# A fused two-block layer on 8 cores: two output projections computed with tokens in rows and split weights

**Profiler page.** The page is one execution under the profiler, slowest core; times in us unless marked ns, Lnnn a source line. Parts: engine busy times, 40 slices in busy tenths (PEclk is TensorE's granted clock), DMA queues, the critical chain, the costliest instruction groups (busy, mean ns, idle before and its releaser), DMA issues. The chain is left out here.

```text
span 1037.5 us, 26511 instructions; the slowest of 8 cores (1022.6 to 1037.5 us)
## 1 busy us (share of the span) xinstructions
PE 875.9 (84%) x11516; PEld 832.0 (80%) x11516; DVE 541.7 (52%) x1296; ACT 288.1 (28%) x641; POOL 215.1 (21%) x227
## 2 busy tenths in 40 slices
PE   4259993858999986479999998499999889999997
PEld 2159993747999984278888898389999879899997
DVE  0756877574798786854676766612220245232201
ACT  2323344263222224533333332241001230131111
POOL 0221432100111223483466440010000010100000
PEclk9769996877999999777999999699999989989999
DMA  7033331023454430000000000799888858868850
GB/s 220 23 107 143 142 102 41 1 71 118 149 204 176 163 138 23 14 24 3 4 4 4 4 4 4 225 355 293 294 263 264 289 183 287 297 208 293 279 201 21
DMA packets 42518, 146.31 MB, mean 141 GB/s; under 512 B 4706, under 2 KB 7522, under 8 KB 41892
## 3 DMA queue, kind: packets, MB, share of 16 engines
q1 hardware_dynamic: 42404, 144.63, 41.7%
HBM read 144.08 MB, written 0.52 MB: 139 GB/s over the span
## 5 line engine op out<-in xcount | busy, mean ns | idle before, releaser
L2414 PE MATMUL be_ps<-be_x,be_raw 128*128 128x130 f32 (+2 forms) x1792 | 208.6, 280 | 7.2 <-ACT be_x L2500 7.0
L2414 PEld LDWEIGHTS be_ps<-be_x,be_raw 128*128 128x128 f32 x1792 | 207.4, 195 | 8.2 <-issue 6.7
L234 PE MATMUL gp_acc<-xn_hi,wg_high 128*128 128x390 f32 (+1 forms) x216 | 54.9, 339 | 51.9 <-PEq L250 31.9
L234 PEld LDWEIGHTS gp_acc<-xn_hi,wg_high 128*128 128x128 f32 x216 | 40.7, 209 | 54.7 <-DVE wg_low L224 32.3
L2414 PE MATMUL be_ps<-be_inner,be_raw 128*128 128x130 f32 (+1 forms) x704 | 79.0, 275 | 0.0
L2414 PEld LDWEIGHTS be_ps<-be_inner,be_raw 128*128 128x128 f32 x704 | 78.9, 191 | 0.0
L2587 DVE RECIPROCAL be_root<-be_root 128x130 f32<-128x130 f32 (+1 forms) x8 | 7.7, 962 | 134.2 <-ACT be_root L2475 134.2
L1028 DVE SCALAR_TENSOR_TENSOR ada_part<-ada,c,ada_part 128x128 f32<-128x128 f32 x238 | 65.3, 348 | 0.2
L234 PE MATMUL rp_acc<-xn_hi,wr_high 128*128 128x390 f32 (+1 forms) x256 | 61.8, 334 | 2.9 <-DVE mixer L1167 2.9
L1147 POOL TENSOR_TENSOR mixer<-rp_edge 128x256 f32<-128x256 f32 (+1 forms) x22 | 23.2, 1070 | 183.6 <-ACT rp_edge L244 183.6
L234 PE MATMUL rp_acc<-xn_lo,wr_high 128*128 128x390 f32 (+1 forms) x256 | 59.6, 325 | 0.0
(11 more groups left out here) (333 smaller groups left out, 1706.2 us busy)
## 6 DMA issues: line engine op xcount, KB each, us to landing
be_raw<-in_ffn_gate SPq DMA_DIRECT2D x44, 512.0 KB, 5.1
be_raw<-in_ffn_up SPq DMA_DIRECT2D x44, 512.0 KB, 5.1
ada<-in_ada SPq DMA_DIRECT2D x34, 512.0 KB, 5.3
be_raw<-in_ffn_down SPq DMA_DIRECT2D x32, 512.0 KB, 4.6
be_raw<-in_conv_in SPq DMA_DIRECT2D x24, 512.0 KB, 5.1
wr_raw<-in_w_rwkv SPq DMA_DIRECT2D x14, 512.0 KB, 5.3
wg_raw<-in_w_gla SPq DMA_DIRECT2D x13, 512.0 KB, 6.3
be_raw<-in_ffn_down SPq DMA_DIRECT2D x16, 384.0 KB, 4.2
```

The source lines that it names most:

```text
L234: mm = pe.matmul(acc[:, s % 2, b, 0:(last - first) * HB], part[:, s % 2, k], x[:, k, first * HB:last * HB], start=(k == 0 and part is self ...
L2414: mm = pe.matmul(bank(n, columns), raw[:, piece % R, at * P:(at + 1) * P], x_of(k), start=(k == 0), stop=(k == len(tiles) - 1))
```

**Starting point.**

- time before, median of 3 (range): 1035.99 us (1035.0 to 1037.6)
- profiled execution, its own time: 1039.3 us
- its span, slowest core (all cores): 1037.5 us (1022.6 to 1037.5)
- PE busy, DVE, ACT, POOL: 84%, 52%, 28%, 21%
- granted TensorE clock, core 7: 0.914
- window 1000 to 1030 us (down projection): PE busy 30.00 of 30.00, clock 1.00, DMA share 0.18
- window 904 to 909 us (after the convolution's output): PE busy 1.75 of 5.00, clock 0.86
- window 909 to 915 us: PE busy 6.00 of 6.00, clock 0.55
- window 912 to 985 us (gate and up): PE busy 73.00 of 73.00, clock 0.98, DMA share 0.83
- conv_out weights, 8 loads of 512 KB: 4.8 us median from issue to landing

**Computes.**

```python
def short_conv_mixer(h, w_in, w_conv, w_out):
    ...                                      # u = gate_c * v, three taps along the tokens
    return (gate_b * conv) @ w_out           # [1024, 1024]

def swiglu(h, w_gate_up, w_down):
    g, u = jnp.split(h @ w_gate_up, 2, axis=-1)
    return (jax.nn.silu(g) * u) @ w_down     # [2816, 1024]

def second_block(x, c, ...):
    ...
        h = short_conv_mixer(h, conv_w_in[j], conv_w[j], conv_w_out[j])
        x = x + g_m[:, None, :] * rms_norm_2(h, norm_gains[i, 1])
        h = modulate(rms_norm_2(x, norm_gains[i, 2]), sh_f, sc_f)
        h = swiglu(h, ffn_w_gate_up[i], ffn_w_down[i])
        x = x + g_f[:, None, :] * rms_norm_2(h, norm_gains[i, 3])
    return x
```

**Modification.** The two projections change their form. The activations (128 channels by the 128 tokens) are stationary and the weights move, 512 output channels at a time, into two banks that hold [tokens, channels]. The operands are in the type that the front end of this kernel already uses for its projections (float32r), each as a high part and a low part (the rest): high times high, high times low and low times high are summed, which is six matmuls for each contraction tile. ScalarE makes the high parts and VectorE the low parts, of the weights in pairs of buffers while the stage runs, and of the activations tile by tile as they are made. The weights of a contraction tile come as 8 blocks of [128, 128] in one piece, so a run in DRAM is 512 bytes where it was 4096. With a token in a row, the norm is one accumulated square per bank and one number per token; the scaled rows are then turned back by 8 transposes on TensorE, and VectorE adds them to the residual.

```diff
+        self.rows("conv_out", dram["conv_out"])
+        self.swiglu("ffn2", dram["ffn2_gate"], dram["ffn2_up"])
+        self.rows("ffn2_down", dram["ffn2_down"])
...
+    def rows(self, stage, weights):
+
+        self.mark(stage, 0)
+        for k in range(weights.shape[2] // P):
+            self.add_pieces([weights[:, :, k * P:(k + 1) * P].rearrange("m p c -> p m c")], weights.shape[0])
+            self.split.append(len(self.pieces) - 1)
+            self.add([(len(self.pieces) - 1, 0)])
...
+        high, low = in_spare("high", [P, 2, KD * P], 0), in_spare("low", [P, 2, KD * P], 2 * KD * P)
+        inner_high, inner_low = in_spare("inner_high", [P, NF, BLK], 4 * KD * P), in_spare("inner_low", [P, NF, BLK], 4 * KD * P + NF * BLK)
+        conv_high, conv_low = in_spare("conv_high", [P, KD, BLK], 4 * KD * P), in_spare("conv_low", [P, KD, BLK], 4 * KD * P + NF * BLK)
+        whole, by_rows, of_token = sb("whole", [P, 2, BLK]), sb("by_rows", [P, 2, 512]), sb("of_token", [P, 4])
...
-                sp.wait_ge(made, steps.last_use[n - R] + 1)
+                if n - R in steps.split:
+                    sp.wait_ge(low_ready, steps.split.index(n - R) + 1)
+                else:
+                    sp.wait_ge(made, steps.last_use[n - R] + 1)
...
-            def down(stage, nth, r):
-                for m in range(KD):
-                    product(steps.first[stage] + m, lambda k: inner[:, k, cols(r)], width(r),
-                            (lambda k: (inner_made, nth * NF + k + 1)) if m == 0 else None)
-                sum_of_outputs(r)
+            def by_rows_of(stage, before, x_high, x_low, ready):
+
+                first = steps.first[stage]
+                count = len(steps.split) - KD if before else KD
+                for k in range(count):
+                    pe.wait_ge(low_ready, before + k + 1)
+                    pe.wait_ge(*ready(k))
+                    at = (before + k) % 2
+                    sums_of = [(x_high, high), (x_high, low), (x_low, high)]
+                    order = [(n, *pair) for n in range(2) for pair in sums_of] if k == count - 1 else [
+                        (n, *pair) for pair in sums_of for n in range(2)]
+                    for i, (n, x_part, w_part) in enumerate(order):
+                        mm = pe.matmul(ps[:, ROWS_AT + n], x_part[:, k, :], w_part[:, at, n * 512:(n + 1) * 512],
+                                       start=(k == 0 and x_part is x_high and w_part is high),
+                                       stop=(k == count - 1 and x_part is x_low))
+                        if k == count - 1 and i % 3 == 2:
+                            mm.then_inc(rows_made, 1)
+                    if k < count - 1:
+                        mm.then_inc(made, 1)
+
+            def turn_rows(r):
+
+                for n in range(2):
+                    pe.wait_ge((rows_scaled_a, rows_scaled_b)[n], BY_TOKEN.index(r) + 1)
+                    for m in range(4):
+                        ins = pe.transpose(ps[:, TURNED_AT + n, m * BLK:(m + 1) * BLK], by_rows[:, n, m * BLK:(m + 1) * BLK],
+                                           cst(core, "ident"))
+                    ins.then_inc(turned, 1)
...
-            for m in range(KD):
-                product(steps.first["conv_out"] + m, lambda k: mixed_conv[:, k], BLK,
-                        (lambda k: (conv_made, k + 1)) if m == 0 else None)
-            sum_of_outputs(CONV_OUT)
+            for n in range(BANKS_OF_TILES):
+                if (steps.first["conv_out"] - 1 - n) % BANKS_OF_TILES in (ROWS_AT, ROWS_AT + 1):
+                    pe.wait_ge(*taken(steps.first["conv_out"] - 1 - n))
+            by_rows_of("conv_out", 0, conv_high, conv_low, lambda k: (whole_low, k + 1))
...
+            turn_rows(CONV_OUT)
+            pe.sem_inc(made, 1)
             from_x("ffn2", 2 * NF, FFN2, with_shift(FFN2))
-            down("ffn2_down", 1, FFN2_OUT)
+            for n in range(BANKS_OF_TILES):
+                if (steps.first["ffn2_down"] - 1 - n) % BANKS_OF_TILES in (ROWS_AT, ROWS_AT + 1):
+                    pe.wait_ge(*taken(steps.first["ffn2_down"] - 1 - n))
+            by_rows_of("ffn2_down", KD, inner_high, inner_low, lambda k: (whole_low, KD + k + 1))
...
+            turn_rows(FFN2_OUT)
...
+            def split_high(q):
+
+                piece = steps.split[q]
+                act.wait_ge(loaded[piece % R], 16 * (piece // R + 1))
+                if 2 <= q < KD or q >= KD + 2:
+                    act.wait_ge(made, steps.first["conv_out" if q < KD else "ffn2_down"] + q % KD + (q // KD - 1) * KD * (q >= KD) - 1)
+                act.copy(high[:, q % 2], raw[:, piece % R]).then_inc(high_ready, 1)
+
+            def whole_to_high(q):
+
+                act.wait_ge(whole_made, q + 1)
+                dst = conv_high[:, q] if q < KD else inner_high[:, q - KD]
+                act.copy(dst, whole[:, q % 2]).then_inc(whole_high, 1)
+
+            def rows_end(r):
+
+                before = 2 * BY_TOKEN.index(r)
+                table_of_roots()
+                for n in range(2):
+                    act.wait_ge(rows_made, before + n + 1)
+                    act.activation(by_rows[:, n], ps[:, ROWS_AT + n], ACT.Square, accum_out=of_token[:, n:n + 1]).then_inc(rows_squared, 1)
+                act.wait_ge(rows_summed, before // 2 + 1)
+                act.activation(of_token[:, 3:4], of_token[:, 2:3], ACT.Sqrt, bias=eps(core, EPS_RMS), scale=1.0 / D).then_inc(rows_rooted, 1)
+                act.wait_ge(rows_inverse, before // 2 + 1)
+                act.activation(by_rows[:, 0], ps[:, ROWS_AT], ACT.Copy, scale=of_token[:, 3:4]).then_inc(rows_scaled_a, 1)
...
+                    if r == FFN2:
+                        if j:
+                            whole_to_high(KD + j - 1)
+                        if j >= NF - 2:
+                            split_high(KD + j - NF + 2)
...
-            drain("conv_out", CONV_OUT)
+            for q in range(KD):
+                if q >= KD - 2:
+                    split_high(q - KD + 2)
+                whole_to_high(q)
+            for q in range(2, KD):
+                split_high(q)
+            rows_end(CONV_OUT)
             take_stream(FFN2, CONV_OUT)
             gates(1, FFN2)
-            drain("ffn2_down", FFN2_OUT)
+            whole_to_high(KD + NF - 1)
+            for q in range(KD + 2, KD + NF):
+                split_high(q)
+            rows_end(FFN2_OUT)
...
-            add_outputs(CONV_OUT)
             add_stream(FFN2)
-            add_outputs(FFN2_OUT)
...
+            def split_low(q):
+                dve.wait_ge(high_ready, q + 1)
+                dve.tensor_tensor(low[:, q % 2], raw[:, steps.split[q] % R], high[:, q % 2].bitcast(F32), ALU.subtract
+                                  ).then_inc(low_ready, 1)
+
+            def whole_to_low(q):
+                dve.wait_ge(whole_high, q + 1)
+                at, of = (conv_high[:, q], conv_low[:, q]) if q < KD else (inner_high[:, q - KD], inner_low[:, q - KD])
+                dve.tensor_tensor(of, whole[:, q % 2], at.bitcast(F32), ALU.subtract).then_inc(whole_low, 1)
+
+            def rows_end(r):
+
+                before = 2 * BY_TOKEN.index(r)
+                dve.wait_ge(rows_squared, before + 2)
+                dve.tensor_tensor(of_token[:, 2:3], of_token[:, 0:1], of_token[:, 1:2], ALU.add).then_inc(rows_summed, 1)
+                dve.wait_ge(rows_rooted, before // 2 + 1)
+                dve.reciprocal(of_token[:, 3:4], of_token[:, 3:4]).then_inc(rows_inverse, 1)
+                dve.wait_ge(rows_inverse, before // 2 + 1)
+                dve.tensor_scalar(by_rows[:, 1], ps[:, ROWS_AT + 1], of_token[:, 3:4], None, ALU.mult).then_inc(rows_scaled_b, 1)
+                for m in range(KD):
+                    if m % 4 == 0:
+                        dve.wait_ge(turned, before + m // 4 + 1)
+                    at = (m % 4) * BLK
+                    ins = dve.scalar_tensor_tensor(h[:, m, own], ps[:, TURNED_AT + m // 4, at:at + BLK], post_gain[r](m), h[:, m, own],
+                                                   ALU.mult, ALU.add)
+                    if m % 2:
+                        ins.then_inc(joined, 1)
```

More of the change, by code:

```diff
@@ L2231, in __init__ @@
     def __init__(self, dram):
-        self.first, self.tiles, self.pieces, self.last_use, self.count = {}, [], [], [], 0
+        self.first, self.tiles, self.pieces, self.last_use, self.split, self.count = {}, [], [], [], [], 0
         self.project("mix_out", dram["w_out"])
@@ L2238, in __init__ @@
                 self.add([(len(self.pieces) - 1, 2 * a + k) for k in range(2)])
-        self.swiglu("ffn1", dram["ffn_gate"], dram["ffn_up"], dram["ffn_down"])
+        self.swiglu("ffn1", dram["ffn_gate"], dram["ffn_up"])
+        self.project("ffn1_down", dram["ffn_down"])
         self.project("gate", dram["ple_gate"])
         self.project("conv_in", dram["conv_in"])
-        self.project("conv_out", dram["conv_out"])
```

(139 more changed lines are left out.)

**Outcome.** The kernel now needs 0.93% more time.

| | before | changed |
|---|---|---|
| time, median | 1036.8 us | 1046.4 us |
| ratio, 95% interval | | 1.0093 [1.0052, 1.0134] |
| span of the profiled execution, slowest core | 1037.5 us (core 7) | 1041.8 us (core 5) |
| spans of all cores | 1022.6 to 1037.5 us | 1024.8 to 1041.8 us |

A forecast was written before the change was run, and what follows sets the result against it. TensorE was taken to bound both projections before, and waiting for the weight split to consume its saving after. The convolution's output (0), down projection (+1.5) and stage ends (+2.5 us) led to 1040 us, range 1034 to 1048.

The forecast's parts named there:

- TensorE's own part: Both projections: six matmuls of 512 columns per contraction tile need about 1.41 us, saving 0.4 us per tile.
- The ring: Both projections: matmuls, cast and subtraction wait on one another over two buffers, 3.8 us for two tiles, 1.9 us each.
- the matmuls' share: TensorE's 1.41 us for six matmuls, counted beside cast 1.05, subtraction 1.22 and handing over 0.15 us.
- The ends of the stages: After each projection's last product: norm, four transposes and eight joins of about 0.35 us add 1 to 1.5 us, together +2.5.
- The clock: Projections: TensorE's gaps of about 1 us in 3.8 may lower its clock, a tail of up to 8 us.
- The smaller DMA packets: Weight loads of the projections: they have 30 us of lead in the ring of slots and should not show.
- the projections: Convolution's output and down projection: 14 us (0) and about 41 us (+1.5), with the first two tiles split ahead.

**Why the prediction was right on the side and short on the size.**

**The main cause.** The changed kernel is slower because the weights' high and low parts have only two buffers, so that matmuls, cast and subtraction of every second tile wait for one another in a closed ring. One turn took 4.11 us for two tiles, 2.06 us a tile, where the old form took 1.79. With a third pair of buffers and nothing else changed the kernel took 1027.2 us instead of 1043.2 beside it, 9.6 us less than the kernel before, and the down projection 31.95 us instead of 45.2. With the cast and the subtraction cut in halves, the turn fell to 3.75 us and the down projection to 41.4.

**TensorE's own part: right.** It was put at 1.41 us a tile, from the front end's pace for the same form. With the ring opened by a third buffer, the chain shows 123 matmuls of 512 columns in 29.06 us, 0.236 us each and 1.42 for six. The new form is a real saving of 0.37 us a tile, about 8 us in 22 tiles; two buffers kept it from showing.

**The ring: the right mechanism, mis-sized.** It was named with its three members and put at 3.8 us a turn, 41 us for the down projection and 14 for the convolution's output. Measured: 4.11, 45.2 and 16.4. The term that was too small is the matmuls' share. It was taken as the pace, 1.41 us, but the chain gives 1.67 us for six matmuls, plus 0.08 us until the cast starts. Cast 1.06, subtraction 1.24 and two short steps of 0.02 and 0.04 us make up the rest of 4.11. The starts of the matmuls show where the extra 0.26 us lie; these are the first three of the last tile on core 5:

```profile
1032.57 0.50 PE L2484 MATMUL be_ps<-be_high,be_inner_high 128*128 128x512 f32 x1 [0.88 <-DVE be_low L2719]
...
1032.90 0.40 PE L2484 MATMUL be_ps<-be_low,be_inner_high 128*128 128x512 f32 x1
...
1033.14 0.40 PE L2484 MATMUL be_ps<-be_high,be_inner_low 128*128 128x512 f32 x1
```

After a wait the second matmul starts 0.33 us after the first, and each later one about 0.23 after the one before it (0.335 and 0.23 in the median of the 22 tiles): 0.10 us more. In a ring the time also counts until the last result is out, 0.40 us after the last start where the pace has 0.24: the other 0.16. The profile models the ends of matmuls, so 1.67 and 0.08 are less sure than their sum, 1.75 us from the first start to the cast. The Trainium skill, "TensorE: Matmul & The Clock Gate", gives for bf16 at full clock (398 + N)/2.4 ns for one matmul (section "Single matmul latency") and N/2.4 + 2.5 ns for the isolated gap (section "Back-to-back issue gap"), which for 512 columns is 379 and 216 ns; the trace here agrees to within a tenth, with 387 to 398 ns of one float32r matmul behind another against a spacing of about 235 in a run of them. The latter section also puts a stream of weight loads and matmuls at about 131 ns for 512 columns; no run here comes near that, and the measured 235 decides.

In the down projection 36.9 us passed from the start of the third tile to that of the last but one, 18 steps of 2.05 us where 1.9 were counted: 2.7 of the 4.2 us by which the stage was underestimated. The rest lies mostly at its two ends: the third tile began 4.1 us after the first, not 3.8, and the last tile began 2.5 us after the one before it, as the two interleaved turns were no longer evenly apart.

**The ends of the stages: wrong.** They were to cost 1 to 1.5 us more each, 2.5 together. They cost 0.2 and 0.0. The estimate priced the new steps too high. Eight joins in a row took 2.16 us together, where 2.8 had been counted; eight transposes took 1.06 us, and the second four lay behind the first joins; the square of the first half was hidden behind the last matmuls. In all, 5.1 us pass from the last matmul's end (1034.2 us) to the last join (1039.4), and the old end needed 5.1 too, from 1030.0 to 1035.1 us. One number per token helps as well: its reciprocal took 0.17 us, that over 128 columns 0.95.

**The clock: not lowered inside the projections.** TensorE was to lose clock by its gaps of about 1 us, for up to 8 us. It was busy 35.9 of 45 us in the changed down projection, in pieces with gaps under 0.9 us, and the granted clock there was 1.00. That is 2.4 GHz, the upper of its two levels. Ahead of gate and up, where TensorE stands still between two stages, the clock fell in both kernels, less in the changed one. From 909 to 915 us the kernel before had 0.55 (core 7), the changed kernel 0.78 (core 5; start and end, length, busy us of PE, PEld, DVE, ACT and POOL, granted clock, DMA share, GB/s):

```profile
909.00:915.00 6.00, 6.00 (x44) 6.00 (x44) 0.74 (x3) 3.28 (x11) 2.18 (x3) 0.78 0.25 79
```

Gate and up took 0.8 us less, for which the prediction had no term. Nearly all of it lies in its first 32 matmuls, which took 6.3 us before and 5.6 in the changed kernel (medians of the cores). The higher clock goes with that; how much of the 0.8 us it made, no run isolates.

**The smaller DMA packets: right that they don't show.** Weights in runs of 512 bytes landed 6.8 us after issue instead of 4.8 for the convolution's output, and 7.9 instead of 4.6 for the down projection (median of its 22 pieces, core 5). But the ring of 18 slots was ahead: every piece of the down projection lay in SBUF at least 18 us before ScalarE cast it, where a lead of 30 us had been counted. With three buffers this lead shrank within the stage from 20 to 11 us (core 4), so there the loads kept up only by their head start.

**The sum.** Predicted +4 to 1040 us: 0 and +1.5 from the projections, +2.5 from the ends. Found: +1.9 and +5.7 from the projections, +0.2 and 0.0 from the ends, -0.8 in gate and up, +7.0 in all. The two comparisons, +9.6 and +6.4 us, lie around it. A saving of 0.37 us a tile was turned into a loss of 0.27 by one buffer too few, and two wrong terms of the prediction partly cancelled in the total: the projections were put 6.1 us too low and the ends 2.3 us too high, while gate and up gave 0.8 us that were not forecast. That the total came closer than its terms is luck.

**What to carry to other kernels.**

Where work is handed around through a few buffers, add the full latencies once around the ring and divide by the number of buffers: TensorE's part goes in with its time from the first start after a wait to the last result, not with its pace. The pace of a tile is this quotient, or the work of the busiest engine where that is longer. Do that before judging the engines' loads: here 1.42, 1.05 and 1.22 us of work a tile made 2.06 with two buffers and 1.42 with three, where the ring alone would allow 4.11 / 3 = 1.37. A page on which three engines each wait for another and none is full shows such a ring. Here another buffer took 13.3 us off the down projection, and a shorter way around, with more work for two engines, 3.8.

**What was not expected of the hardware.**

- Small gaps left the clock alone. TensorE stood still 9 of 45 us in the down projection, never longer than 0.9 us at a time, and stayed at a granted clock of 1.00. After the one gap of 3 us ahead of gate and up, the kernel before got 0.55 for the next 6 us (core 7). The length of a gap alone doesn't settle it: with three buffers, core 6 passed the same boundary, 4.16 us from the last matmul of the projection to the first of gate and up, with a granted clock of 1.00 from 896 to 906 us, while core 4, with 4.17 us, had 0.72 from 905 to 911 us.
- Runs of 512 bytes cost DMA time. These two windows are of the changed kernel (core 5) and the kernel before (core 7), from 965 to 985 us:

```profile
965.00:985.00 20.00, 20.00 (x182) 20.00 (x181) 6.17 (x22) 3.69 (x13) 0.00 (x0) 1.00 0.95 249
```

```profile
965.00:985.00 20.00, 20.00 (x182) 20.00 (x181) 5.34 (x17) 2.01 (x5) 0.00 (x0) 1.00 0.82 278
```

With down-projection weights under way in both, the DMA engines moved 249 GB/s at a share of 0.95, which I estimate as 262 for a full share; with runs of 4096 and 3072 bytes it was 278 at 0.82, or 339. The Trainium skill, "DMA: Bandwidth & Descriptors", section "Specifications", puts the smallest transfer for line rate at 512 B; the measurement decides here, and 512-byte runs reached about three quarters of the rate of the long ones. SyncE, which starts the loads, also took longer to issue such a load, 1.7 us in the median in this stretch where it had been 0.33.
